# Recurrence and last norm of a two-layer trunk: first seeds on VectorE, a wide group norm, the result by halves of the heads, 256 more columns as fused passes

## The edit

It has four parts: the first two seeds are made by VectorE, and one pair of Gram matrices runs ahead of the first product, so that the last level has none; the group norm runs as four passes over 512 columns with broadcast statistics, for each half of the heads; the result is turned and gated by halves of the heads (banks in `result_bank`), and the projection waits for the first half only at its start; in the last norm's second tile ScalarE writes 256 columns instead of 512, and VectorE does the other 256 from PSUM with two fused passes.

```diff
-        def act_normed(s, st, t):
+        def act_normed(s, st, t, cols=512):
...
-            nc.scalar.activation(X[:, t, 0:512], PS[:, 2 * t, :], ACT.Identity, scale=mv[:, t, 2:3],
+            nc.scalar.activation(X[:, t, 0:cols], PS[:, 2 * t, 0:cols], ACT.Identity, scale=mv[:, t, 2:3],
...
-                ins = nc.vector.scalar_tensor_tensor(out=X[:, t, 512:D], in0=PS[:, 2 * t + 1, :], scalar=mv[:, t, 0:1],
-                                                     in1=GB[:, 0, 512:D], op0=ALU.subtract, op1=ALU.mult)
-                link(ins)
-                link.sync()
-                nc.vector.scalar_tensor_tensor(out=X[:, t, 512:D], in0=X[:, t, 512:D], scalar=mv[:, t, 2:3],
-                                               in1=GB[:, 1, 512:D], op0=ALU.mult, op1=ALU.add).then_inc(s_zv, 1)
+                parts = [(2 * t + 1, slice(512, D))]
                 if LAST_GP[t] < 512:
-                    cols = slice(LAST_GP[t], 512)
-                    v.wait_ge(s_za, TT + t + 1)
-                    link(nc.vector.tensor_tensor(X[:, t, cols], X[:, t, cols], GB[:, 0, cols], ALU.mult))
-                    link.sync()
-                    nc.vector.tensor_tensor(X[:, t, cols], X[:, t, cols], GB[:, 1, cols], ALU.add).then_inc(s_zv, 1)
+                    parts.append((2 * t, slice(LAST_GP[t], 512)))
+                for b, cols in parts:
+                    if b == 2 * t:
+                        v.wait_ge(s_za, TT + t + 1)
+                    link(nc.vector.scalar_tensor_tensor(out=X[:, t, cols], in0=PS[:, b, cols.start % 512:(cols.stop - 1) % 512 + 1],
+                                                        scalar=mv[:, t, 0:1], in1=GB[:, 0, cols], op0=ALU.subtract, op1=ALU.mult))
+                link.sync()
+                for b, cols in parts:
+                    nc.vector.scalar_tensor_tensor(out=X[:, t, cols], in0=X[:, t, cols], scalar=mv[:, t, 2:3],
+                                                   in1=GB[:, 1, cols], op0=ALU.mult, op1=ALU.add).then_inc(s_zv, 1)
...
+        result_bank = ((4, 2), (6, 4))
...
             def first_inverse(c):
...
-                v.wait_ge(r[f"seed_ready{w}"], c // 2 + 1)
-                if c >= 2:
+                if c < 2:
+                    v.wait_ge(r["unit_ready"], c + 1)
+                    link(V.tensor_tensor(DT[c], GMB[c][:, :, 0, :],
+                                         SMT[:, :].rearrange("p (o t) -> p o t", o=1).to_broadcast([P, KT, CH]), ALU.mult))
+                    link.sync()
+                else:
+                    v.wait_ge(r[f"seed_ready{w}"], 1)
                     v.wait_ge(r[f"turned_inverse_ready{w}"], LEVELS - 1)
                 V.transpose(flat(DG[w]), flat(DT[c])).then_inc(r[f"factor_ready{w}"], 1)
...
+                by_head = lambda m, part: m[:, 512 * part:512 * part + 512].rearrange("p (h d) -> p h d", h=8)
+                own = lambda m, part: m[:, t, 8 * part:8 * part + 8, 0:1].to_broadcast([P, 8, HD])
+                roots = RS.rearrange("p t (h o) -> p t h o", o=1)
+                y = YTK[:, t, :]
                 for part in range(2):
-                    heads = [(h, slice(h * HD, (h + 1) * HD)) for h in range(8 * part, 8 * part + 8)]
-                    for h, cols in heads:
-                        link(V.scalar_tensor_tensor(out=YTK[:, t, cols], in0=YTK[:, t, cols], scalar=MVS[:, t, h, 0:1],
-                                                    in1=LG[:, cols], op0=ALU.subtract, op1=ALU.mult))
-                    link.sync()
-                    for h, cols in heads:
-                        ins = V.scalar_tensor_tensor(out=YTK[:, t, cols], in0=YTK[:, t, cols], scalar=RS[:, t, h:h + 1],
-                                                     in1=RES[:, t, cols], op0=ALU.mult, op1=ALU.add)
-                    ins.then_inc(r["normed_ready"], 1)
+                    link(V.tensor_tensor(by_head(y, part), by_head(y, part), own(MVS, part), ALU.subtract))
+                link.sync()
+                for part in range(2):
+                    link(V.tensor_tensor(by_head(y, part), by_head(y, part), own(roots, part), ALU.mult))
+                link.sync()
+                for part in range(2):
+                    link(V.tensor_tensor(by_head(y, part), by_head(y, part), by_head(LG, part), ALU.mult))
+                link.sync()
+                for part in range(2):
+                    V.tensor_tensor(by_head(y, part), by_head(y, part), by_head(RES[:, t, :], part),
+                                    ALU.add).then_inc(r["normed_ready"], 1)
 
             def gated(t):
-                for c in range(2):
-                    v.wait_ge(r["result_turned"], 2 * t + c + 1)
-                    n = t * P + c * CH
-                    V.tensor_tensor(KTT[:, :, n:n + CH], bank(4 + 2 * t + c), GTT[:, :, n:n + CH],
-                                    ALU.mult).then_inc(r["result_ready"], 1)
+                by_chunk = lambda m: m.rearrange("p k (c t) -> p c k t", c=2)
+                for part in range(2):
+                    v.wait_ge(r["result_turned"], 2 * t + part + 1)
+                    ks, tile = slice(4 * part, 4 * part + 4), slice(t * P, (t + 1) * P)
+                    V.tensor_tensor(by_chunk(KTT[:, ks, tile]),
+                                    PS[:, result_bank[t][part]:result_bank[t][part] + 2, 256 * part:256 * part + 256].rearrange("p c (k t) -> p c k t", k=4),
+                                    by_chunk(GTT[:, ks, tile]), ALU.mult).then_inc(r["result_ready"], 1)
...
             first_inverse(0)
+            first_inverse(1)
             masked(2, 0)
-            first_inverse(1)
             masked(3, 0)
...
-            for c in range(NCH):
+            unit(g, 0)
+            unit(g, 1)
+            for c in range(2, NCH):
                 unit(g, c)
                 seed(g, c)
...
-                        if part:
-                            ins.then_inc(r["result_turned"], 1)
+                    ins.then_inc(r["result_turned"], 1)
...
             grams(1, 0)
+            grams(1, 1)
             for lv in range(1, LEVELS + 1):
                 product(0, lv)
                 product(1, lv)
-                grams(*[(1, 1), (0, 2), (0, 3), (1, 2), (1, 3)][lv - 1])
+                if lv < LEVELS:
+                    grams(*[(0, 2), (0, 3), (1, 2), (1, 3)][lv - 1])
                 inverse(0, lv)
                 inverse(1, lv)
...
             turn_result(0)
-            pe.wait_ge(r["result_ready"], 2)
-            project_out(pe, KTT, WO, 0, loaded)
+            pe.wait_ge(r["result_ready"], 1)
+            project_out(pe, KTT, WO, 0, loaded, second_half=lambda: pe.wait_ge(r["result_ready"], 2))
             turn_result(1)
-            pe.wait_ge(r["result_ready"], 4)
-            project_out(pe, KTT, WO, 1, loaded, last_chunk=lambda: pe_transpose(pe, 3, 0))
+            pe.wait_ge(r["result_ready"], 3)
+            project_out(pe, KTT, WO, 1, loaded, second_half=lambda: pe.wait_ge(r["result_ready"], 4), last_chunk=lambda: pe_transpose(pe, 3, 0))
...
-                    act_normed(s, 3, t)
+                    act_normed(s, 3, t, LAST_GP[t])
```

More of the change, by code:

```diff
@@ L415, in norm_last @@
                 shift_of(t).then_inc(s_scl, 1)
-                ins = nc.vector.scalar_tensor_tensor(out=X[:, t, 512:D], in0=PS[:, 2 * t + 1, :], scalar=mv[:, t, 0:1],
-                                                     in1=GB[:, 0, 512:D], op0=ALU.subtract, op1=ALU.mult)
-                link(ins)
-                link.sync()
-                nc.vector.scalar_tensor_tensor(out=X[:, t, 512:D], in0=X[:, t, 512:D], scalar=mv[:, t, 2:3],
-                                               in1=GB[:, 1, 512:D], op0=ALU.mult, op1=ALU.add).then_inc(s_zv, 1)
-                if LAST_GP[t] < 512:
-                    cols = slice(LAST_GP[t], 512)
-                    v.wait_ge(s_za, TT + t + 1)
-                    link(nc.vector.tensor_tensor(X[:, t, cols], X[:, t, cols], GB[:, 0, cols], ALU.mult))
-                    link.sync()
-                    nc.vector.tensor_tensor(X[:, t, cols], X[:, t, cols], GB[:, 1, cols], ALU.add).then_inc(s_zv, 1)
+                parts = [(2 * t + 1, slice(512, D))]
+                if LAST_GP[t] < 512:
+                    parts.append((2 * t, slice(LAST_GP[t], 512)))
[4 more added lines that the diff above has]
+                                                        scalar=mv[:, t, 0:1], in1=GB[:, 0, cols], op0=ALU.subtract, op1=ALU.mult))
+                link.sync()
+                for b, cols in parts:
+                    nc.vector.scalar_tensor_tensor(out=X[:, t, cols], in0=X[:, t, cols], scalar=mv[:, t, 2:3],
+                                                   in1=GB[:, 1, cols], op0=ALU.mult, op1=ALU.add).then_inc(s_zv, 1)
         def gp_norm_last(g):
@@ L1561, in inverse @@
                 else:
-                    pe.wait_ge(r[f"seed_ready{w}"], wave + 1)
                     if wave:
+                        pe.wait_ge(r[f"seed_ready{w}"], 1)
```

(5 more changed lines are left out.)

## What the kernel has to compute

```python
def step(state, inp):
    r_t, d_t, k_t, v_t, kk_t, a_t = inp
    sa = jnp.einsum('bhvk,bhk->bhv', state, kk_t)
    state = (state * d_t[:, :, None, :] - sa[..., None] * (kk_t * a_t)[:, :, None, :]
             + v_t[..., None] * k_t[:, :, None, :])
    return state, jnp.einsum('bhvk,bhk->bhv', state, r_t)
...
ym = jnp.mean(y, axis=-1, keepdims=True)                 # 16 heads of 64
yv = jnp.mean(jnp.square(y - ym), axis=-1, keepdims=True)
y = ((y - ym) * lax.rsqrt(yv + GN_EPS)).reshape(b, s, d) * lnx_g + lnx_b
bonus = jnp.sum(rh * kh * r_k, axis=-1, keepdims=True) * vh
y = (y + bonus.reshape(b, s, d)).astype(x.dtype)
return (y * g) @ w_o
...
x = _layer_norm(DN_ALPHA * x + mix, ln_mix_g[layer], ln_mix_b[layer])
ff = _moe(x, ...)
x = _layer_norm(DN_ALPHA * x + ff, ln_ffn_g[layer], ln_ffn_b[layer])
```

## The kernel as it stood

| What | Before |
|---|---|
| median of 3 runs (lowest to highest) | 1340.69 us (1340.3 to 1341.34) |
| profiled execution, its own time | 1340.99 us |
| its span in the profile | 1339.3 us |
| busy share PE / DVE / ACT / POOL | 98% / 33% / 20% / 6% |
| chain that ended last, by engine | PE 94%, DVE 3%, issue 1% |
| granted TensorE clock | 0.998 |
| HBM read over the span | 335 GB/s |

### Profiler output for the unedited kernel

How to read it: one execution, slowest core, us unless ns; L and a number is a source line. 1 busy time by engine, 2 the same in 40 slices (tenths; PEclk the granted TensorE clock), 3 DMA queues, 4 the chain that set the end, 5 groups by cost and what they waited for, 6 DMA issues and landing times.

```text
span 1339.3 us, 23533 instructions
## 1 busy us (share of the span) xinstructions
PE 1311.9 (98%) x9748; PEld 748.5 (56%) x9748; DVE 441.9 (33%) x1002; ACT 264.5 (20%) x524; POOL 82.4 (6%) x124
## 2 busy tenths in 40 slices
PE   9999999999999999999999999999999999999997
PEld 8889444444434343438688988734444443444433
DVE  2245122222212222227663665422222122222214
ACT  1232111111111111112432330211111111111111
POOL 7312000000000000000003201100000000000001
PEclk9999999999999999999999999999999999999999
DMA  5697899999999999994542016798999999999993
GB/s 189 163 382 299 323 368 404 422 421 422 421 422 422 421 422 422 421 390 125 183 158 97 4 62 244 312 388 349 421 421 421 423 422 422 422 422 423 422 421 155
DMA packets 98822, 450.37 MB, mean 336 GB/s; under 512 B 16193, under 2 KB 45505, under 8 KB 49089
## 3 DMA queue, kind: packets, MB, share of 16 engines
q1 hardware_dynamic: 98752, 449.34, 83.5%
HBM read 448.26 MB, written 1.05 MB: 335 GB/s over the span
## 4 chain that ended last, share of the span: by engine, by line
PE 94%; DVE 3%; issue 1%; ACT 0%; POOL 0%; DMA 0%; DVEq 0%
PE PS L1883 32%; PE PS L1922 17%; PE PS L1930 10%; PE PS L1854 7%; PE PS L536 4%; PE PS L498 3%; PE PS L1393 2%; PE PS L1379 2%; PE PS L1418 2%; PE PS L1902 1%; PE PS L1568 1%; PE PS L1894 1%; PE PS L1552 1%; PE PS L521 1%; PE PS L1937 1%; PE PS L2003 1%
## 5 line engine op out<-in xcount | busy, mean ns | idle before, releaser
L2234 DVE TENSOR_TENSOR y_parts<-PS,y_parts 128x512 fp32r<-128x512 f32 x128 | 88.5, 691 | 216.6 <-ACT y_parts L2136 216.6
L2208 DVE SCALAR_TENSOR_TENSOR AR<-AR,PS 128x256 f32<-128x256 f32 x64 | 30.7, 480 | 386.5 <-ACT AR L2114 386.5
L1930 PE MATMUL PS<-y_parts,token_map 128*128 128x512 f32 x496 | 146.5, 417 | 0.0
L1883 PE MATMUL PS<-AR,xT 128*64 128x512 f32 x512 | 115.7, 593 | 5.7 <-issue 5.7
L1930 PEld LDWEIGHTS PS<-y_parts,token_map 128*128 128x128 f32 x496 | 83.5, 188 | 60.9 <-issue 50.3
L1922 PE MATMUL PS<-AR 128*64 128x512 f32 x512 | 116.9, 598 | 0.0
L1922 PE MATMUL PS<-RING,AR 128*64 128x512 f32 x496 | 116.9, 598 | 0.0
L1883 PE MATMUL PS<-AR 128*64 128x512 f32 x512 | 115.5, 592 | 0.0
L2136 ACT CAST y_parts<-PS 128x512 fp32r<-128x512 f32 x128 | 74.9, 586 | 172.0 <-PE PS L1922 172.0
L1883 PE MATMUL PS<-RING,xT 128*64 128x512 f32 x480 | 108.1, 592 | 0.0
L1883 PE MATMUL PS<-RING,AR 128*64 128x512 f32 x480 | 108.1, 592 | 0.0
(11 more groups left out here) (324 smaller groups left out, 1479.8 us busy)
## 6 DMA issues: line engine op xcount, KB each, us to landing
RING<-in_moe_w_gate SPq DMA_DIRECT2D x64, 1024.0 KB, 11.8
RING<-in_moe_w_up SPq DMA_DIRECT2D x64, 1024.0 KB, 13.9
AR<-in_moe_w_gate SPq DMA_DIRECT2D x64, 1024.0 KB, 13.1
AR<-in_moe_w_up SPq DMA_DIRECT2D x64, 1024.0 KB, 15.1
AR<-in_moe_w_down SPq DMA_DIRECT2D x64, 1024.0 KB, 13.9
RING<-in_moe_w_down SPq DMA_DIRECT2D x62, 1024.0 KB, 15.0
AR<-in_ab_w_in SPq DMA_DIRECT2D x16, 512.0 KB, 4.4
AR<-in_rw_w_o SPq DMA_DIRECT2D x4, 1024.0 KB, 5.5
```

The costliest lines, as they stand in the source:

```text
L1883: ins = nc.tensor.matmul(PS[s * B:(s + 1) * B, 4, :], gathered(k)[:, c:c + B], gate_and_up(slots[s])[:, k, :, :], start=(k == 0), stop=(k ...
L1930: ins = nc.tensor.matmul(PS[:, 2 * t + h, :], OHT[:, half, t, :], YS[:, n, h * 512:(h + 1) * 512], start=False, stop=True, skip_group_chec ...
L2208: nc.vector.scalar_tensor_tensor(out=HH[0:2 * B, :].rearrange("p (k j) -> p k j", k=FT), in0=by_row(SIL[0:2 * B, :]), scalar=GC[:, buf:buf ...
L2234: nc.vector.tensor_tensor(YS[:, 1, h * 512:(h + 1) * 512], PS[:, 5 + h, :], YS[:, 0, h * 512:(h + 1) * 512], ALU.subtract).then_inc(q["low ...
```

## Forecast, written ahead of the run

TensorE, 98% busy, was taken to bound the kernel, with only its waits on GpSimd and VectorE chains winnable. 1.8 + 2.5 + 0.9 = 5.2 us gave 1335.5 us, range 1333.8 to 1337.7.

## Timing with the edit

Change in run time: -0.28%.

| | Before | After |
|---|---|---|
| median of 9 runs (lowest to highest), us | 1341.82 (1340.3 to 1344.31) | 1338.69 (1336.96 to 1339.45) |
| ratio, 95% interval | | 0.9972 [0.9963, 0.998] |
| profiled execution, own time / span, us | 1340.99 / 1339.3 | 1336.97 / 1335.2 |
| VectorE / GpSimd instructions | 1002 / 124 | 956 / 122 |
| TensorE busy; chain by engine | 98%; PE 94%, DVE 3%, issue 1% | 98%; PE 95%, DVE 3%, ACT 1%, issue 1% |

The ratio makes the gain 3.8 us (1341.82 x 0.0028), with 2.7 to 5.0 us as its interval; the two medians differ by 3.1 us and the two profiled executions by 4.0 us. The forecast was 5.2 us. The runs of each kernel spread over 2.5 to 4 us, so where the time went is read from the two traces.

What follows compares the result with a forecast made beforehand.

Steps and rivals of the forecast that it cites:

- the group norm and the result: Wide norm passes and turning by halves before the projections: 1.5 us in the first token tile, 1.0 us in the second.
- the Gram block of the last level: Recurrence's last level: the gram of 1.03 us moves into an idle gap of TensorE, gaining 1.0 us.
- the last norm: Kernel's end: two passes of 0.87 and 0.83 us become two fused ones of about 0.4 us, gaining 0.9 us.
- the first half turn while the second was normed: Result stage: VectorE finishes over 1 us earlier, TensorE's recurrence ends last, and the projection starts after one gating pass.
- The seeds and Gram blocks: Recurrence: about 0.8 us from the two seeds and 1.0 us from the last level's gram, together 1.8 us.
- the two seeds on VectorE: Start of the recurrence: GpSimd seeds of 1.27 and 1.28 us become VectorE passes of about 0.65 us, giving about 0.8 us.
- The first seed: First seed on VectorE: probably runs beside GpSimd's second unit pass and gains nothing.
- masks now behind the seeds: After the seeds: TensorE's next gram waits for these masks, losing some of the seeds' gain; no separate size given.
- The carry to the end: Expert stage: its loads and matmuls both follow the projection, so the gain should carry; weights stream at 422 GB/s.

## Afterwards

### Why the prediction was right in its direction and too large

The change made the kernel faster, by a ratio of 0.9972 [0.9963, 0.998], and the main cause is the group norm and the result: in the traces the first projection of the second layer follows the start of the norm 1.93 us sooner (6.81 us instead of 8.74 us) and the second projection loses 0.89 us less, 2.8 us of the 4.1 us by which the spans differ. With just these two parts taken out again the ratio was 0.9996 [0.9985, 1.0007], no difference that can be measured. The prediction gave 5.2 us and 1335.5 us, with 1337.7 us as its upper bound; 1338.69 us lies above it. Two terms of its sum failed, the Gram block of the last level and the last norm, and it put nothing down for the spread from execution to execution.

**The group norm and the result: 2.5 us forecast, 2.82 us in the traces.** The mechanism held in the main (1.93 us for 1.5 us in the first tile, 0.89 us for 1.0 us in the second). The four wide passes over each half took 0.69 us each whether the operand was broadcast or not, so VectorE's norm took 5.28 us (789.95 to 795.23) instead of 6.62 us. One detail missed: the prediction let the first half turn while the second was normed, and TensorE's own recurrence end last. In fact both ended together, at 795.20 and 795.23 us, and both halves turned behind them. In the first tile the wide norm and the halves earned about half each: with the result by chunks of tokens again the stage was 0.90 us longer, because turning and gating took 1.09 and 1.30 us there instead of 0.79 and 0.70 us, and with the norm by single heads again it was 0.83 us longer. The stage itself repeats: 6.81 us in two more traces that kept both parts, and 7.07 us in a third. In the second tile, where VectorE's norm was done long before, only the halves count (0.89 us).

**The seeds and Gram blocks: 1.8 us forecast, 0.92 us in the traces.** The prediction gave 0.8 us for the two seeds on VectorE, without a sum for it, and at the second product it is 0.82 us (8.00 us after the first Gram products instead of 8.82 us). Part of that is luck. The first seed was to gain nothing and lost 0.49 us (1.76 us instead of 1.27 us), as it ran beside GpSimd's second unit pass; when that pass was made to wait, the seed took 0.69 us. The second seed gained 0.69 us (0.59 us instead of 1.28 us). Most of the rest comes from what the prediction did not price: that unit pass, 1.23 us, left the chain, and a transpose of 0.71 us came onto it. Then 0.3 us were lost again. The prediction said that TensorE's next Gram block would wait for masks now behind the seeds, but took nothing off for it. In the trace such a mask releases the block, from the second product to the first level's inverse products it is 2.31 us instead of 2.02 us, and at the fourth level the kernel was 0.51 us ahead.

The step that failed most is the next one, that the Gram block taken out of the last level is worth its 1.03 us. The last level gave 0.41 us: from the fourth level's inverse products to the last ones it is 3.87 us instead of 4.28 us. TensorE, freed of the block, waited for VectorE, which ran a transpose, a mask, a transpose and a factor in a row. Taking one 0.65 us mask out of that row gave back 0.33 us at the last inverse products, and then ScalarE's copies held it up. Work taken from a busy engine shortened the stage only down to the next engine's chain.

**The last norm: 0.9 us forecast, 0.36 us in the traces.** The step that failed is the price of 0.4 us for each fused pass over 256 columns. From PSUM the pass added 0.46 us to the chain, but from SBUF 0.86 us, because GpSimd's add read SBUF at the same time; with GpSimd left 1 column of 256, the pass took 0.40 us. The prediction had used the 0.87 us of a 256-column pass beside GpSimd for the seeds, and left it out here, where it stood on the old kernel's chain itself.

**The carry to the end held, with a small loss.** 4.00 us at the second projection were 3.90 us at the last experts. A further 0.23 us went between the last experts' matmuls and the last norm's first statistics (15.01 us instead of 14.78 us). That loss goes with the wide group norm: the five traces that have it show 15.01 to 15.02 us, and the three with the norm by heads 14.78 to 14.79 us, though VectorE's code for this stage is the same in all but the kernel before. In the chain it is a gap of 0.52 us in VectorE's own queue, where VectorE waited for TensorE in the traces without it; what fills the gap is not shown.

**The baseline.** The time was forecast from three runs of the kernel before, at 1340.69 us; over nine runs its median was 1341.82 us. Five of the changed kernel's nine runs took 1338.69 to 1339.45 us at mean granted clocks of 0.995 to 0.997, the other four 1336.96 to 1337.08 us at 0.998 to 0.999, so the median hangs on how many runs fell on either side. The sum was too large in any case, 0.9 + 2.8 + 0.4 us for 1.8 + 2.5 + 0.9 us. That alone would not have left the range: the measured gain of 3.8 us, taken from 1340.69 us, gives 1336.9 us. Nor would the later baseline alone: 5.2 us taken from 1341.82 us give 1336.6 us. The two together put the median above the upper bound, and for the spread the sum had no term. What sets the spread is not shown.

### What to carry to other kernels

When work is moved off the engine that holds a chain, price the chain of the next engine before booking the whole of it: here a block of 1.03 us gave 0.4 us. Where a pass on one engine and the steps behind it on others end a stage one after the other, price each: here the wide norm and the turning by halves, put back one at a time, each cost about half of 1.93 us. And price a VectorE pass with two SBUF operands by whether GpSimd works on SBUF at that moment: beside GpSimd 0.40 us became 0.86 us, and 0.69 us became 1.75 us.

### What the runs showed of the hardware

**VectorE beside GpSimd.** A VectorE pass over 512 columns with both operands in SBUF took 1.75 us beside a GpSimd pass of SBUF operands and 0.69 us without it. Passes with one operand in PSUM were not delayed: in the kernel before, masks kept 0.65 us beside a GpSimd pass of 1.27 us, and the fused pass of the last norm over 256 columns from PSUM took 0.48 us beside GpSimd's product and also with GpSimd left one column of 256. Transposes, with one SBUF operand, kept 0.71 us. The Trainium skill (SBUF - State Buffer, section "SBUF: two separate sides") says that VectorE and GpSimd share one port pair as an exclusive lock, and that a VectorE op with two SBUF inputs waits for the whole of a GpSimd instruction that started first. The traces fit that: the added 1.06 us are most of GpSimd's pass of 1.23 us. A duration alone can't tell a wait from a slower pass, so that part rests on the page.

**TensorE's clock can fall inside the recurrence.** In three of the eight traces the granted clock fell to its lower level (1.2 of 2.4 GHz) shortly after a thin stretch in a last level, in which TensorE waited 0.36 to 0.61 us at a time. These are windows of the changed kernel with only its group norm put back to passes of one head (busy us and instructions of PE, PEld, DVE, ACT, POOL, then the granted clock, DMA share and GB/s):

```profile
780.00:782.00 2.00, 1.43 (x91) 1.35 (x90) 0.95 (x3) 1.73 (x3) 0.00 (x0) 1.00 0.00 0
782.00:784.00 2.00, 1.92 (x67) 1.70 (x60) 2.00 (x16) 1.55 (x5) 0.00 (x0) 0.70 0.04 8
784.00:786.00 2.00, 2.00 (x42) 2.00 (x42) 1.21 (x9) 1.18 (x1) 0.00 (x0) 0.50 0.00 0
786.00:788.00 2.00, 2.00 (x72) 2.00 (x70) 1.04 (x15) 0.21 (x1) 0.00 (x0) 0.95 0.03 8
```

At 784 to 786 us TensorE was busy throughout and did 42 matmuls where 786 to 788 us hold 72. A thin stretch alone does not do it: in the changed kernel's own trace TensorE was busy for 1.40 us of 746 to 748 us and for 1.56 us of 784 to 786 us, and the clock stayed at 1.00. Two of the three traces also show 0.57 and 0.58 near the start of the layer (612 to 616 us), and there the recurrence begins 1.4 and 1.5 us late.

**A stage that no edit touched varied by 2 us at the full clock.** From the first right side to the state's update ahead of the norm the kernel before took 37.55 us and the changed one 37.37 us; the other traces took 36.81 to 39.82 us. The 39.82 us had a lower clock in that stage, but 38.85 us came without one, and no run shows why. Effects below 1 us were therefore read from lengths within one trace.
